# Experts' stage in the same block as the router, raw rows gathered with their factor, and token pairs turned by a diagonal

## The edit

The experts' stage no longer opens a block of its own: `experts` returns the program of each engine, which `out_projection` runs behind the router's in the same block. The engines wait for the number of rounds by a semaphore. The scaled rows are no longer made or stored. The residual's rows in DRAM get 16 more elements, which hold the token's factor (512 pieces of 64 bytes, one DMA), and the gather takes rows of 1040 elements from there. ScalarE makes for each pair a diagonal matrix of its 128 factors, and TensorE turns a pair by eight 128x128 products with that diagonal, where there were sixteen 64x64 transposes. Between the list's product and the experts TensorE runs 48 products of a constant 128x128 tile whose result nobody reads. The load of the seventh w_down tile moves ahead, as do those of the last gate and up slots; that of the sixth gate slot goes behind the residual's store.

```diff
+ROW = D + 16
...
                     load_expert(sp, A, M, 2, 2)
+                    load_matrix(sp, A, M, "down", NBD - 1, NBD - 1)
...
                     load_matrix(sp, A, M, "down", EARLY, EARLY)
-                    load_matrix(sp, A, M, "gate", EARLY + 1, EARLY + 1)
                     sp.wait_ge(added, TT * NU)
                     sp.dma_start(kept[:, :, done:D], h[:, :, done:D]).then_inc(M["h_out"], 16)
-                    head.store_rows(sp)
+                    load_matrix(sp, A, M, "gate", EARLY + 1, EARLY + 1)
+                    head.store_factors(sp)
+                    load_matrix(sp, A, M, "gate", NBG - 1, NBG - 1)
+                    load_matrix(sp, A, M, "up", NBG - 1, NBG - 1)
                     sp.wait_ge(M["h_out"], 32)
                     load_matrix(sp, A, M, "gate", HOME, HOME)
                     load_matrix(sp, A, M, "up", HOME, HOME)
-                    sp.wait_ge(M["xn_in"], 16 * TT)
-                    load_matrix(sp, A, M, "gate", NBG - 1, NBG - 1)
-                    load_matrix(sp, A, M, "up", NBG - 1, NBG - 1)
+                    then.sync(sp)
...
                     head.lists.product(pe, 0, head.at, head.t_bank)
+                    keep_busy(pe, const, banks[3], 48)
+                    then.tensor(pe)
...
-        for c in range(TT):
-            act.activation(self.rows[:, c, :], self.h[:, c, :], ACT.Copy, scale=self.rs[:, c:c + 1]).then_inc(self.scaled, 1)
+        act.activation(self.factors[:, :, :], self.rs[:, :].unsqueeze(2).to_broadcast([P, TT, ROW - D]), ACT.Copy).then_inc(self.scaled, 1)
...
-    def store_rows(self, sp):
-        for c in range(TT):
-            sp.wait_ge(self.scaled, c + 1)
-            sp.dma_start(self.M["xn_dram"][c * P:(c + 1) * P, :], self.rows[:, c, :]).then_inc(self.M["xn_in"], 16)
+    def store_factors(self, sp):
+        sp.wait_ge(self.scaled, 1)
+        sp.dma_start(self.M["h_dram"].rearrange("(c p) d -> p c d", p=P)[:, :, D:ROW], self.factors[:, :, :]).then_inc(self.M["factors_out"], 16)
...
-        self.pairs = [s.sb_right(f"gathered{j}", [P, D]) for j in range(GB)]
+        self.pairs = [s.sb_right(f"gathered{j}", [P, ROW]) for j in range(GB)]
...
-        pool.indirect_dma_start(out=self.pairs[i % GB][:, :], out_offset=None, in_=self.M["xn_dram"],
+        pool.indirect_dma_start(out=self.pairs[i % GB][:, :], out_offset=None, in_=self.M["h_dram"],
...
-        pool.wait_ge(self.M["xn_in"], 16 * TT)
+        pool.wait_ge(self.M["h_out"], 32)
+        pool.wait_ge(self.M["factors_out"], 16)
...
-        t_bank = [s.ps(f"gathered_ps{j}") for j in range(2)]
+        t_wide = s.ps("gathered_ps", KC * P)
+        t_bank = [t_wide[:, j * 512:(j + 1) * 512] for j in range(2)]
...
+            eng.wait_ge(M["counted"], 1)
...
-        with nc.Block() as block:
-
-            @block.sync
-            def _(sp):
-                last = rounds(sp)
-                load_matrix(sp, A, M, "down", NBD - 1, NBD - 1)
...
+        def sync(sp):
+            last = rounds(sp)
...
-                def turn_tokens(rnd, e):
-                    i, at_half = e // 2, slice(e % 2 * CAP, (e % 2 + 1) * CAP)
-                    pe.wait_ge(x_in[i % GB], uses(rnd, i, GB, NP) * 16 + 16)
-                    pe.sem_inc(seen_pe)
-                    cols = pairs[i % GB][at_half, :].rearrange("c (p k) -> c k p", k=KC)
-                    for k in range(KC):
-                        x = pe.transpose(t_bank[e % 2][:, k * CAP:(k + 1) * CAP], cols[:, k, :], const["ident"][at_half, at_half])
-                    x.then_inc(turned, 1)
...
+            def turn_pair(rnd, i):
+                pe.wait_ge(diagonal, rnd * NP + i + 1)
+                pe.sem_inc(seen_pe)
+                if i:
+                    pe.wait_ge(t_st, rnd * NE + 2 * i)
+                cols = pairs[i % GB][:, 0:D].rearrange("c (p k) -> c k p", k=KC)
+                for k in range(KC):
+                    x = pe.matmul(t_wide[:, k * P:(k + 1) * P], cols[:, k, :], scale[:, i % 2, :], start=True, stop=True)
+                x.then_inc(turned, 1)
...
+                turn_pair(rnd, 0)
+                for e in range(NE):
+                    if e % 2 and e + 1 < NE:
+                        turn_pair(rnd, (e + 1) // 2)
...
+            def diagonal_of(rnd, i):
+                act.wait_ge(x_in[i % GB], uses(rnd, i, GB, NP) * 16 + 16)
+                act.sem_inc(seen_act)
+                act.activation(scale[:, i % 2, :], const["ident"][:, :], ACT.Copy, scale=pairs[i % GB][:, D:D + 1]).then_inc(diagonal, 1)
+
+            with act.Fori(0, rounds(act)) as rnd:
+                act.wait_ge(places_free, rnd + 1)
+                diagonal_of(rnd, 0)
+                for e in range(NE):
+                    if e % 2 == 0 and e + 2 < NE:
...
+            def store_tokens(rnd, e):
+                dve.wait_ge(turned, rnd * NP + e // 2 + 1)
+                dve.tensor_tensor(xT[e % 2][:, :, :], t_wide[:, :].rearrange("p (k h c) -> p h k c", k=KC, h=2)[:, e % 2, :, :],
+                                  M["gain"][:, :].unsqueeze(2).to_broadcast([P, KC, CAP]), ALU.mult).then_inc(t_st, 1)
...
-                out_projection(nc, const, wts, mixT, const["h"], "wo", early=(A, M, split))
-            experts(nc, A, const, const["h"], M["xn_dram"], y_dram, M, T)
...
+            stage = experts(nc, A, const, const["h"], y_dram, M, T)
+            M["down"].append(stage.down_room)
+            with Scope(nc) as kept:
+                kept.sb("mixer_out_kept", [P, KC, S])
+                kept.sb("w_down6_kept", [P, FC, D])
+                out_projection(nc, const, wts, mixT, const["h"], "wo", early=(A, M, split), then=stage)
```

More of the change, by code:

```diff
@@ L1 @@
 import itertools
+from collections import namedtuple
 from contextlib import ExitStack
@@ L1414, in _, with out_projection @@
                     act.activation(rs[:, i % 2, :], rs[:, i % 2, :], ACT.Exp, scale=-0.5).then_inc(rstd, 1)
-def out_projection(nc, const, wts, xT, h, tag, out=None, early=None):
+def out_projection(nc, const, wts, xT, h, tag, out=None, early=None, then=None):
     NU = len(wts.cols)
@@ L1432, in out_projection @@
         banks = [s.ps(f"{tag}_ps{i}") for i in range(nb)]
-        head = None if early is None else Router(s, *early[0:2], const, h, xT, banks[4:6])
+        head = None if early is None else Router(s, *early[0:2], const, h, banks[4:6])
         x_high, x_low, ready, added, stored = (s.sem(f"{tag}_{n}") for n in ("x_high", "x_low", "ready", "added", "stored"))
@@ L1542, in _ @@
                     head.scale(act)
+                    then.scalar(act)
             @block.gpsimd
@@ L1550, in _ @@
                     head.lists.open_round(pool)
+                    then.gpsimd(pool)
             @block.vector
@@ L1569, in _, with __init__ @@
                     head.choose(dve)
+                    then.vector(dve)
 class Router:
     MADE = 13
-    def __init__(self, s, A, M, const, h, room, spare):
+    def __init__(self, s, A, M, const, h, spare):
         self.A, self.M, self.const, self.h = A, M, const, h
@@ L1580, in __init__ @@
         self.lists = M["lists"]
-        self.rows = room[:, :, :].rearrange("p k t -> p (k t)").rearrange("p (c d) -> p c d", c=TT)
+        self.factors = s.sb("ffn_factor_rows", [P, TT, ROW - D])
         self.w = s.sb("router_w", [P, KC, NL])
@@ L1776, in choose @@
         step(dve.tensor_reduce(self.rf[:, :], self.steps[:, :], AX_X, ALU.add))
-        step(dve.tensor_copy(M["rounds"][:, 0:1], self.rf[:, :]))
+        dve.tensor_copy(M["rounds"][:, 0:1], self.rf[:, :]).then_inc(M["counted"], 1)
+        dve.wait_ge(M["counted"], 1)
 class Lists:
@@ L1849, in load_expert, with experts @@
         load_matrix(sp, A, M, name, j, e)
-def experts(nc, A, const, h, xn_dram, y_dram, M, T):
+ExpertStage = namedtuple("ExpertStage", "down_room sync gpsimd tensor scalar vector")
+def experts(nc, A, const, h, y_dram, M, T):
     with Scope(nc) as s:
@@ L1861, in experts @@
         s.sb("last_slot", [P, 2 * KC * DE])
-        wd.append(s.sb("w_down6", [P, FC, D]))
+        down_room = s.sb("w_down6", [P, FC, D])
+        scale = s.sb("token_diagonal", [P, 2, P])
         at = s.sb("at_place", [P, 2 * TT, CAP], F16)
@@ L1876, in experts @@
         places_free, weighed = s.sem("places_free"), s.sem("choice_weights")
-        turned, t_st = s.sem("gathered_turned"), s.sem("gathered_stored")
+        turned, t_st, diagonal = s.sem("gathered_turned"), s.sem("gathered_stored"), s.sem("token_diagonal_ready")
         gu, silu, mul_r = s.sem("gate_up_ready"), s.sem("silu_ready"), s.sem("hidden_multiplied")
@@ L1881, in experts @@
         y_out = s.sems("expert_written", YB)
-        seen, seen_sp, seen_pe = s.sem("waits_seen"), s.sem("slots_seen"), s.sem("gathers_seen")
+        seen, seen_sp, seen_pe, seen_act = s.sem("waits_seen"), s.sem("slots_seen"), s.sem("gathers_seen"), s.sem("diagonals_seen")
         rows = y_dram[0:2 * S, :].rearrange("(c p k) d -> p c k d", p=P, k=2)
@@ new lines, in sync @@
```

(212 more changed lines are left out.)

165 lines of the change are left out of this document (removed).

## What the kernel has to compute

```python
def hier_moe(x2d, w_grp, b_grp, w_exp, b_exp, w_gate, w_up, w_down):
    grp_prob = jax.nn.softmax(xf @ w_grp + b_grp, axis=-1)
    g_val, g_idx = lax.top_k(grp_prob, 1)
    exp_logits = (xf @ w_exp + b_exp).reshape(T, N_GROUPS, EXPERTS_PER_GROUP)
    sel = jnp.take_along_axis(exp_logits, g_idx[:, :, None], axis=1)[:, 0]
    e_val, e_idx = lax.top_k(jax.nn.softmax(sel, axis=-1), TOP_K_IN_GROUP)
    weights = g_val * e_val / jnp.sum(e_val, axis=-1, keepdims=True)
...
    for e in range(N_EXPERTS):
        h = jax.nn.silu(x2d @ w_gate[e]) * (x2d @ w_up[e])
        y = y + combine[:, e:e + 1] * (h @ w_down[e])
    return y

# in first_block
h = h + jnp.concatenate([o_sb, o_rw], axis=-1) @ w_out[l]
xn = rmsnorm(h, norm_ffn_g[l]).reshape(B * S, D)
y = hier_moe(xn, ...)
h = h + y.reshape(B, S, D)
```

## The kernel as it stood

| what | value |
|---|---|
| median of 3 runs | 1328.87 us (1327.86 to 1337.52) |
| profiled execution: its own time | 1331.05 us |
| profiled execution: span | 1329.3 us |
| mean granted TensorE clock | 0.973 |
| PE busy | 1223.6 us (92%) |
| DVE busy | 561.5 us (42%) |
| ACT busy | 490.1 us (37%) |
| POOL busy | 155.9 us (12%) |
| HBM traffic | 186.58 MB read, 17.86 MB written |

### Its profile

One profiled execution on the slowest core, in us unless ns is written; L12 is line 12 of the kernel. 1 busy time (PEld: TensorE's weight loads), 2 busy tenths in 40 slices (PEclk: granted clock), 3 DMA queues, 4 the chain that ended last, 5 costly groups with the idle time before them and its releaser, 6 DMA issues. The chain is left out here.

```text
span 1329.3 us, 24569 instructions
## 1 busy us (share of the span) xinstructions
PE 1223.6 (92%) x10447; PEld 968.1 (73%) x10447; DVE 561.5 (42%) x1025; ACT 490.1 (37%) x873; POOL 155.9 (12%) x213
## 2 busy tenths in 40 slices
PE   5999999999979749999983899999999999999988
PEld 5787775699949725666541898888886678888888
DVE  2433563344355313333224633344428764553242
ACT  4324636603145301111112524555537654322230
POOL 4000004200000001111110001121200016300000
PEclk9999999999999969999996999999999999999989
DMA  4332100000029979999997166333307127223031
GB/s 160 109 103 82 32 1 0 9 5 3 4 64 359 365 287 406 418 417 419 418 414 273 50 176 130 91 96 96 95 1 103 58 55 265 64 64 95 0 111 48
DMA packets 93351, 197.63 MB, mean 149 GB/s; under 512 B 9854, under 2 KB 73948, under 8 KB 80316
## 3 DMA queue, kind: packets, MB, share of 16 engines
q1 hardware_dynamic: 87772, 185.58, 40.4%
q0 software_dynamic: 4896, 8.40, 1.7%
q10 hardware_dynamic: 576, 2.10, 0.4%
HBM read 186.58 MB, written 17.86 MB: 154 GB/s over the span
## 5 line engine op out<-in xcount | busy, mean ns | idle before, releaser
L1983 PE MATMUL hidden_ps<-w_gate,gathered_t 128*64 128x256 f32 x384 | 90.1, 388 | 0.3 <-DVE gathered_t L2060 0.3
L1983 PE MATMUL hidden_ps<-w_up,gathered_t 128*64 128x256 f32 x384 | 90.1, 388 | 0.0
L666 DVE TENSOR_TENSOR w_in_low<-w_in_raw,w_in_high 128x2048 fp32r<-128x2048 f32 x19 | 43.6, 2293 | 99.9 <-ACT w_in_high L658 99.9
L2904 PE MATMUL gate_ps<-block_in_high,gate_w_high 128*128 128x512 f32 x192 | 75.9, 395 | 1.0 <-PEq L2573 1.0
L2904 PE MATMUL gate_ps<-block_in_high,gate_w_low 128*128 128x512 f32 x192 | 74.9, 390 | 0.0
L2904 PE MATMUL gate_ps<-block_in_low,gate_w_high 128*128 128x512 f32 x192 | 74.8, 390 | 0.0
L1983 PEld LDWEIGHTS hidden_ps<-w_gate,gathered_t 128*64 128x64 f32 x384 | 51.5, 139 | 27.4 <-issue 1.7
L605 PE MATMUL u_ps<-mixer_in_high,w_in_high 128*128 128x512 f32 x160 | 63.6, 398 | 1.7 <-DVE w_in_low L666 1.7
L2419 POOL TENSOR_TENSOR qk_sq_low<-y_a_b,qk_sq_high 128x512 fp32r<-128x512 f32 x29 | 37.5, 1293 | 228.5 <-ACT qk_sq_high L2405 228.5
L2040 ACT ACTIVATE silu<-hidden_ps 64x256 f32<-64x256 f32 x32 | 12.0, 375 | 136.9 <-PE hidden_ps L1983 136.9
L605 PE MATMUL u_ps<-mixer_in_low,w_in_high 128*128 128x512 f32 x160 | 62.3, 389 | 0.0
(11 more groups left out here) (541 smaller groups left out, 3335.9 us busy)
## 6 DMA issues: line engine op xcount, KB each, us to landing
w_down<-exp_w_down_dram SPq DMA_DIRECT2D x27, 1024.0 KB, 26.0
w_gate<-exp_w_gate_dram SPq DMA_DIRECT2D x24, 1024.0 KB, 18.3
w_up<-exp_w_up_dram SPq DMA_DIRECT2D x24, 1024.0 KB, 20.3
w_in_raw<-w_in_dram SPq DMA_DIRECT2D x20, 1024.0 KB, 5.8
slot_scratch_and_keys<-w_in_dram SPq DMA_DIRECT2D x14, 1024.0 KB, 5.4
vb<-w_in_dram SPq DMA_DIRECT2D x6, 1024.0 KB, 5.8
gate_w_raw_odd<-w_in_dram SPq DMA_DIRECT2D x6, 1024.0 KB, 6.1
slot_scratch_and_keys<-exp_w_down_dram SPq DMA_DIRECT2D x5, 1024.0 KB, 26.7
```

What stands on the lines that cost most here:

```text
L666: dve.tensor_tensor(self.part[1][self.at(n)], self.shaped(n), self.part[0][self.at(n)], ALU.subtract).then_inc(self.low, 1)
L1983: x = pe.matmul(g_bank[e % 2][a * CAP:(a + 1) * CAP, 0:DE], xT[e % 2][:, k, :], w[:, k, :], start=(k == 0), stop=(k == KC - 1))
L2904: m = pe.matmul(bank[n % NBANK][:, :], wts.parts(unit, k, w)[a], hT[b][:, k, :], start=(k == 0 and a + b == 0), stop=(k == KC - 1 and a == 1))
```

## Forecast, written ahead of the run

Limits: the 48 products before the first expert, then full DMA engines with TensorE nearly full. Turning 1.7 us earlier plus 3 us from full clock gave 4.7, about 5 us off the kernel: 1323.5 us, range 1317.5 to 1329.

## Measured

Slower: a run takes 2.2% more time than it did.

The kernel with the change took 1359.51 us (median of 4 runs, 1358.27 to 1361.42) against 1328.67 us before: a ratio of 1.0218, 95% interval 1.0173 to 1.0263. It became about 31 us slower, and the interval lies wholly above 1. The profiled execution took 1358.27 us, with a span of 1356.3 us and a mean granted clock of 0.979.

A forecast was written before the change was run, and what follows sets the result against it.

The forecast's parts named there:

- the same 1.95 us: Experts' stage: eight products of two records take 1.95 us per pair, sixteen old turnings about 2; nothing gained on TensorE.
- the front of the stage: Place list to first expert: gather starts some 4 us earlier, near 468; turning starts near 482.5, 1.7 us earlier.
- the clock rose about 6 us after the first constant product: In the 48 products: about 6 us pass at half speed before TensorE reaches full clock.
- 15 were forecast: The 48 products, the new limit: 6 + 36 x 0.244 = 15 us, from 467.3 to about 482.
- The forecast gain there of 4.7 us: Before the first expert: turning 1.7 us earlier, full clock worth 3 more; up to 8 if the clock rises sooner.
- such a gain reaches the end: An earlier first expert frees slots earlier, the weight stream moves with it; about 5 us reach the kernel's end.
- The full DMA engines: Experts' stage: DMA engines full at share 1.02, 418 GB/s, while TensorE is nearly full too.
- The way named as the strongest to the other side: Clock stays at half through all 48 products: 23 us, turning 7 us later, kernel about 1335 us; no own chance given.

The follow-up runs named there:

- The kernel with the six added rows: Changed kernel plus, behind the 48 products, unread products with stationary steps 1, 2, 4, 8 and transposes with steps 1, 8; 1375.57 us (one run).

## Review

### Why the prediction was wrong

The prediction was 1323.5 us, a gain of about 5; measured were 1359.51 us, a loss of 31.

The step that failed is a price. The prediction said that in the experts' stage nothing is gained or lost on TensorE, since eight products of two records "take the same 1.95 us" as the sixteen old transposes. It took that from the router's products, which are also exact float32 with a 128x128 stationary tile. But the router's weights lie densely, and the gathered columns are taken at a step of eight. With that step the sixteen records of a pair's turning took 3.99 us, 0.25 us each instead of 0.12. The main cause of the outcome is this: the stationary operand of the new float32 products is read from every eighth column. With that read made dense and nothing else changed, the kernel took 1325.43 us (its features then come in another order, so its output is not the reference's); with the old transposes put back alone, 1326.29.

The profile before seemed to say that the step is harmless, because the old transposes had it too and took about 0.12 us each. That holds only for transposes: on a quiet stretch sixteen took 1.96 us with the step and 1.91 dense, while sixteen records of full products took 3.98 and 1.95. Of the two rows that the price rested on, the router's products lacked the step and the old transposes lacked the full product; the new instruction has both.

Turning a loss per pair into one of the kernel: a pair of experts took TensorE 12.95 us before and 15.43 after, 2.48 us more. Of these 2.05 are the step, since with dense columns the period was 13.38 us. The other 0.43 are the dense diagonal products themselves against the old transposes, so "the same 1.95 us" was a little short even without the step. Over the 15 periods between the first and last pair 2.48 us make 37. The stage grew by 29.2 only. Before, TensorE had stood idle in it for 7.7 us ahead of the down products (2.6 us put down to the DMA of w_down, 5.1 to nothing that the profile shows), and in the changed kernel that idle time is gone: the slack was used up first.

What was right: the front of the stage. The gather started 1.15 us behind the place list instead of 4.8; the clock rose about 6 us after the first constant product; the 48 products took 13.74 us where 15 were forecast. The forecast gain there of 4.7 us stands against 5.5 from the list to the first silu with the old turning put back, and right too was that such a gain reaches the end: that kernel was 5.5 us faster. The full DMA engines were also read rightly, as far as the runs go: with eight whole transposes in place of the products a pair took 12.50 us, and the kernel still took 1328.04.

The way named as the strongest to the other side, a clock that stays low through the 48 products and a kernel of 1335 us, did not occur: the clock was 0.57 from 473 to 476 us and 1.00 from 476 to the products' end. So the kernel came out slower, but not for the reason that the prediction had named for it; a slow turning was no case in it at all. Without these products the kernel took 1355.82 us, which overlaps the change's own interval; whether they are worth their place stayed open. With a turning that is not slow, leaving them out was not tried.

The Trainium skill, "SBUF — State Buffer", in its note on SBUF cachelines, says that SBUF has lines of 16 bytes and that a line must be hit at least twice for full bandwidth. The measured steps agree for full products: a step of 8 bytes is nearly free and one of 16 doubles the time. They do not agree for transposes, which pay next to nothing at 32 bytes. The note also gives four float32 as how far one can stride for free, and there the measurement decides against it: a step of four columns is those 16 bytes. The rule of two hits would have doubled the turning in the prediction.

### What to carry to other kernels

The price of a TensorE instruction is to be taken from a row that has the same mode (product or transpose), the same shape and the same step of the stationary operand; one that shares two of the three can be wrong by a factor of two. Where float32 columns must be taken four or more apart, a transpose does it at no extra cost. Eight 128x128 transposes with the step took 1.16 us, where the eight products that also scale took 4.09, and 2.05 from dense columns. Applying the factor elsewhere, or laying the rows out densely first, would avoid this price; no kernel here does either and still computes the reference. A stage where TensorE has little slack beside full DMA engines hides a gain on TensorE and shows a loss in full beyond that slack: here 29 us of 37.

### What the runs showed of the hardware

- Full float32 products, 16 records with 128 stationary and 128 moving columns, at full clock: 1.95 us dense, 2.05 at a step of two columns, 3.90 at four, 3.98 at eight. Transposes: 1.91 dense, 1.96 at eight.
- The slow read hardly follows TensorE's clock: 4.16 us at 0.50 and 3.99 at 1.00. Dense constant products do follow it: 24 records in the 5 us from 470 us at 0.50, so about 3.3 us for sixteen, against 1.95 at 1.00. So the step costs about 0.8 us for sixteen records at the low clock and 2 at the high one.
- In the changed kernel the granted clock fell to 0.51 from 496 to 498 us and was 0.64 from 498 to 500, with TensorE busy throughout; the fall begins inside the second slow turning (493.19 to 497.38 us). Before it TensorE had been idle for 0.8 us ahead of the first gate and up products and for 1.0 at 492 us. The kernel with the six added rows shows the same behind its first turning, 0.64 and 0.51 from 500 to 504 us. With dense columns the clock stayed at 1.00 there, but it did so too behind the second slow turning of the kernel without the 48 products, so a slow turning alone does not explain it. The cause was not tested; some five gate and up steps at 0.42 us instead of 0.21 make it about 1 us.

```profile
496.00:498.00 2.00, 2.00 (x10) 1.59 (x11) 0.58 (x1) 0.00 (x0) 0.00 (x0) 0.51 1.01 422
498.00:500.00 2.00, 2.00 (x16) 1.11 (x14) 0.11 (x1) 0.00 (x0) 0.99 (x1) 0.64 0.27 90
```
